# Two token groups of a four-layer decoder trunk take turns behind every mixer, instead of one after the other

### Which function is being tuned?

```python
def swiglu(x, w_in, w_down):
    a = x @ w_in
    gate, up = jnp.split(a, 2, axis=-1)
    return (jax.nn.silu(gate) * up) @ w_down

def trunk(x, ...):
    h = x
    for i in range(4):                      # D_MODEL 1024, D_FF 2816
        g = norm_g[i]
        f = swiglu(rmsnorm(h, g[0]), ffn_w_in[i, 0], ffn_w_down[i, 0])
        h = h + 0.5 * rmsnorm(f, g[1])
        xm = rmsnorm(h, g[2])
        # m = mixer i of xm: 0 Conformer convolution, 1 short gated convolution,
        #     2 chunked gMLP spatial gating, 3 multi-scale causal pooling
        h = h + rmsnorm(m, g[3])
        f = swiglu(rmsnorm(h, g[4]), ffn_w_in[i, 1], ffn_w_down[i, 1])
        h = h + 0.5 * rmsnorm(f, g[5])
    return h
```

### Which lines change?

The order becomes stages. A stage is what one group does from behind one mixer to the end of its next mixer: the second FFN of the layer before, the first FFN of the layer, the mixer. Group 0 and group 1 take stages in turn, and two last stages hold the second FFN of layer 3 of each. When a tile leaves its mixer (`leave`), it is normalised and the normalised rows are written to a DRAM buffer `xd`; its residual rows are written to a DRAM buffer `hd` and the other group's are loaded into the same place (`keep_h`). The other group's normalised tile is read from `xd` by a transposing DMA (`fetch`), as soon as the outgoing group's last row on that tile has been issued. Group 1's input is normalised during the first FFN of group 0 (`early_x`). The weights are loaded twice as before, and their order follows the stages. In layer 3, the down projection ran its last two tiles interleaved, six weight blocks apart (`skew` 6), and the FFN behind the pooling began with four feature pairs; now the tiles run singly and that FFN begins with two. Core of the diff:

```diff
+def stages():
+    out = []
+    for l in range(4):
+        for g in range(NG):
+            out.append((g, (([('f', l - 1, 1)] if l else []) + [('f', l, 0)] + ([('m', l, 0)] if l < 3 else []))))
+    for g in range(NG):
+        out.append((g, [('f', 3, 1)]))
+    return out
+
+
...
+    def fetch(g, t, after):
+        k = t.idx % 4
+        ev = ('xl%d' % k, number())
+        put('fetch', ev, g, t, uniq(after + (turned_to[g, t.idx],) + fetched[k]))
+        fetched[k] = (ev,)
+        xkey[t.idx] = (ev,)
+        arrived.add(t.idx)
+
+    def keep_h(g, g2, t, add, nr, delay, first):
+        yield delay
+        after = (nr,)
+        if g is not None:
+            k = t.idx % 2
+            while k in keeping:
+                yield None
+            keeping.add(k)
+            hp = ('hp%d' % k, number())
+            put('keeph', hp, g, t, (add,))
+            yield 9.0
+            keeping.discard(k)
+            after = (hp, nr)
+        load_h(g2, t, after, first)
+
+    def leave(g, r, t, gk, at0):
+        g2 = 1 - g
+        a = scol()
+        sq = ('sqh',) + r
+        put('sqh', sq, (hkey[t.hs],), t, a, to_junk(sq))
+        rstd(sq, ('powh',) + r, t.P, a, False)
+        yield 3.0
+        while not pools['xmb']:
+            yield None
+        k, f = take('xmb')
+        nr = ('nrm',) + r
+        put('nrm', nr, ('powh',) + r, t, a, k, f, 'gpre' if gk is None else gk[0], (gpre_key(r) if gk is None else gk[1])())
+        ev = ('xt%d' % k,) + r
+        put('keepx', ev, g, t, k, nr)
+        give('xmb', k, ev)
+        turned_to[g, t.idx] = ev
+        S.spawn(('sw', t.idx), keep_h(g, g2, t, ('add',) + r, nr, max(1.0, at0 + 12.0 * t.idx + 14.0 - S.now), r[:2] == (0, 0)))
+
+    def early_x(t, tmp_ev):
+        while not pools['tmp']:
+            yield None
+        k, f = take('tmp')
+        ld = ('st%d' % k, 'early', t.idx)
+        put('earlyx', ld, t, k, f)
+        yield 9.0
+        a = scol()
+        r = ('early', t.idx)
+        sq = ('sqh',) + r
+        put('sqt', sq, ld, k, a, to_junk(sq))
+        rstd(sq, ('powh',) + r, 128, a, False)
+        yield 3.0
+        while not pools['xmb']:
+            yield None
+        x_, fx = take('xmb')
+        nr = ('nrm',) + r
+        put('nrmt', nr, ('powh',) + r, a, k, x_, fx, gpre_key(r)())
+        give('tmp', k, nr)
+        ev = ('xt%d' % x_,) + r
+        put('keepx', ev, 1, t, x_, nr)
+        give('xmb', x_, ev)
+        turned_to[1, t.idx] = ev
 
...
+    def chain(r, t, b, half, out=None):
         yield from post(r, t, b, 'gpost', gpost_key(r), half)
         yield 1.2
-        yield from pre(r, t, 'gpre', gpre_key(r))
-
-    def load_x(g, t, before):
-        ev = ('x%d' % t.hs, g, t.idx)
-        put('loadx', ev, g, t, before)
+        if out is not None and not t.fold:
+            yield from leave(r[0], r, t, None, out)
+        else:
+            yield from pre(r, t, 'gpre', gpre_key(r))
+
+    def load_h(g, t, before, first):
+        ev = ('x%d' % t.hs, g, t.idx, AT.si)
+        put('loadx' if first else 'loadh', ev, g, t, before)
         hkey[t.hs] = ev
 
...
     def chain_last(g, r, t, b):
         yield from post(r, t, b, 'gpost', gpost_key(r), True, final=g)
-        if g + 1 < NG and t.idx == 8:
-            t7 = Tok(7, 128, 2)
-            t7.hs = 8
-            load_x(g + 1, t7, (('add',) + r, ('fsum', 'powp') + r))
-            yield 14.0
-            yield from pre(r, t7, 'gpre', gpre_key(r))
-        elif g + 1 < NG and t.idx < 7:
-            load_x(g + 1, t, (('add',) + r,))
-            yield 9.0
-            yield from pre(r, t, 'gpre', gpre_key(r))
+        if g == 0 and not t.fold:
+            S.spawn(('sw', t.idx), keep_h(None, 1, t, None, ('add',) + r, 1.0, False))
 
     def need(nt):
+        if AT.swapped:
+            for t in nt.taus:
+                if t.fold:
+                    S.need((AT.g, t.idx))
+                else:
+                    S.until(lambda: t.idx in arrived)
+            return
         for t in nt.taus:
-            S.need(t.idx)
-            S.need(t.hs)
+            S.need((AT.g, t.idx))
 
...
+    def tok_rows(site, taus, src, ready, keys, nk, spawn, skew=0, out=False):
         MODE.chain = 'B'
         taus = by_turn(taus)
         WS.slow = S.now + SLOW + sum((2 if t.fold else 4) * (512 / 2400.0 + 0.0025) * len(keys) for t in taus)
@@ -592,6 +692,8 @@
                 S.pump()
             hold(b, b + 1)
             spawn(t, site + (t.idx,), b)
+            if out and not t.fold:
+                fetch(1 - site[0], t, (ev,))
...
+    def ffn_down(g, l, s, taus, spawn, skew=0, out=False):
+        for t in taus:
+            S.until(lambda: ('sw', t.idx) not in S.live)
         tok_rows((g, l, 2 * s), taus, 'gb', lambda kb, t: (gbkey[2 * kb, t.idx], gbkey[2 * kb + 1, t.idx]),
-                 [(g, 'fd', l, s, kb) for kb in range(NQ)], NJ, spawn, skew)
+                 [(g, 'fd', l, s, kb) for kb in range(NQ)], NJ, spawn, skew, out)
 
     def spawn_m(t, r, b):
-        S.spawn(t.idx, chain(r, t, b, False))
+        if not left:
+            left.append(S.now)
+        S.spawn((AT.g, t.idx), chain(r, t, b, False, left[0]))
+
+    left = []
 
     def spawn_f(t, r, b):
-        S.spawn(t.idx, chain(r, t, b, True))
+        S.spawn((AT.g, t.idx), chain(r, t, b, True))
 
...
         pe(0.9, ('dmul',) + r2, 'dmul', ('dmul',) + r2, t, b, uniq(f0 + f1), DV.dwb, fresh('tensor', (cp,) + DV.dwkey))
         DV.dmul = ('dmul',) + r2
+        if not t.fold:
+            fetch(1 - g, t, (('dmul',) + r2,))
         yield 0.9
         sm, wm = w_get((g, 'gpm', 0))
         sf, wf = w_get((g, 'gpf', 0))
@@ -1208,7 +1327,10 @@
 
         yield from post(r2, t, b, sm, gm, False)
         yield 1.2
-        yield from pre(r2, t, sf, gf, 4.0)
+        if t.fold:
+            yield from pre(r2, t, sf, gf, 4.0)
+        else:
+            yield from leave(g, r2, t, (sf, gf), at1)
 
...
+    S.spawn('setup', setup_gen(), 45.0)
+    for t in TAUS[1]:
+        S.spawn(('early', t.idx), early_x(t, None), 36.0 + 9.0 * t.idx)
+
+    plan = stages()
+    for si, (g, items) in enumerate(plan):
+        taus, nts = TAUS[g], NTS[g]
+        for ii, (kind, l, s) in enumerate(items):
+            AT.g, AT.si = g, si
+            AT.swapped = si > 0 and ii == 0
+            out = ii == len(items) - 1 and si + 1 < len(plan)
+            if ii == 1 or ii == 0 and len(items) == 1:
+                left.clear()
+            if kind == 'm':
+                arrived.clear()
+                (mixer_a, mixer_b, mixer_c)[l](g, nts, taus)
+                continue
             r0 = l * 6
-
-            def gains_f0(r0=r0):
-                row_gains(r0 + 1, r0 + 2)
-
-            def gains_f1(r0=r0, l=l, g=g):
-                row_gains(r0 + 5, r0 + 6 if l < 3 else (0 if g + 1 < NG else None))
-
-            if g == 0 and l == 1:
+            prev = plan[si - 1] if AT.swapped else None
+            dprev = prev is not None and prev[1][-1] == ('f', 3, 0)
+
+            def gains(r0=r0, l=l, s=s, g=g, prev=prev, dprev=dprev, first=si == 0):
+                if prev is not None:
+                    for i in range(9):
+                        S.until(lambda: (1 - g, i) not in S.live)
+                if first:
+                    for i in range(8):
+                        S.need(('early', i))
+                if dprev:
+                    o = 1 - g
+                    w_free([(o, 'lo', 0), (o, 'hi', 0)], DV.final, *((('dhs', 0),) if o == 0 else ()))
+                    w_free([(o, 'dwb', 0)], DV.dmul)
+                    w_free([(o, 'gpm', 0)], DV.mul)
+                    w_free([(o, 'gpf', 0)], DV.nrm)
+                if s == 0:
+                    row_gains(r0 + 1, r0 + 2)
+                else:
+                    row_gains(r0 + 5, r0 + 6 if l < 3 else None)
+
+            if g == 0 and (l, s) == (1, 0):
                 S.spawn('dsmp', d_sample_gen(), 45.0)
                 S.spawn('dwgt', d_weight_gen(), 80.0)
-            ffn_in(g, l, 0, nts, 2, gains_f0, begin if l == 0 else None)
-            if g == 0 and l == 1:
+            ffn_in(g, l, s, nts, 2, gains, begin if si == 0 else None, 8 if si == 0 else None)
+            if g == 0 and (l, s) == (1, 0):
                 S.need('dsmp')
                 S.need('dwgt')
-            if l == 0:
+            if si == 0:
                 S.need('setup')
-            if l < 3:
-                ffn_down(g, l, 0, taus, spawn_f)
-                (mixer_a, mixer_b, mixer_c)[l](g, nts, taus)
-                ffn_in(g, l, 1, nts, 2, gains_f1)
+            if (l, s) == (3, 0):
+                arrived.clear()
+                d_prep(g)
+                ffn_down(g, l, s, taus, lambda t, r, b: S.spawn((g, t.idx), chain_d(g, r, t, b)))
+            elif (l, s) == (3, 1):
+                arrived.clear()
+                ffn_down(g, l, s, taus, lambda t, r, b: S.spawn((g, t.idx), chain_last(g, r, t, b)), out=out)
             else:
-                d_prep(g)
```

(126 more changed lines are left out.)

107 lines of the change are left out of this document (52 added, 55 removed).

### Where does the old version spend its time?

How to read it: one execution, slowest core, us unless ns; L and a number is a source line. 1 busy time by engine, 2 the same in 40 slices (tenths; PEclk the granted TensorE clock), 3 DMA queues, 4 the chain that set the end, 5 groups by cost and what they waited for, 6 DMA issues and landing times.

```text
span 4721.4 us, 83135 instructions; the slowest of 8 cores (4688.2 to 4721.4 us)
## 1 busy us (share of the span) xinstructions
PE 4561.9 (97%) x30378; PEld 2714.5 (57%) x30378; DVE 1663.7 (35%) x2577; ACT 1316.6 (28%) x2738; POOL 602.5 (13%) x1099
## 2 busy tenths in 40 slices
PE   8998999999999899998999979999999998999999
PEld 5554656556565465655656556565665654656564
DVE  3245232372322532235232443223723235232522
ACT  3234122242222422224121232222422224121521
POOL 2111111120111210101111011011111112010110
PEclk9998999999999999999999989999999999999999
DMA  9558637264262653623667376373653626435351
GB/s 179 99 116 141 108 69 134 52 120 92 46 119 50 114 90 57 108 46 66 111 133 117 63 135 119 55 125 54 124 92 60 122 57 119 86 61 111 59 105 41
DMA packets 297733, 442.65 MB, mean 94 GB/s; under 512 B 160815, under 2 KB 206063, under 8 KB 297326
## 3 DMA queue, kind: packets, MB, share of 16 engines
q0 software_dynamic: 87840, 319.79, 40.5%
q1 hardware_dynamic: 209502, 117.55, 11.5%
HBM read 705.68 MB, written 18.60 MB: 153 GB/s over the span
## 4 chain that ended last, share of the span: by engine, by line
PE 89%; DMA 3%; DVE 2%; issue 2%; ACT 2%; SPq 1%; POOL 0%; DVEq 0%; ACTq 0%; POOLq 0%
PE ps L1603 28%; PE ps L1586 26%; PE ps L1591 26%; PE ps L1686 4%; PE ps L1704 1%; PE ps L1694 1%; SPq L2406 1%; PE ps L1636 1%; PE ps L1641 1%; DMA big<-wst 1%; DMA big<-xg 1%; DVE big L1961 1%; ACT big L1807 1%; ACT big L1796 1%; DMA big<-big 1%
## 5 line engine op out<-in xcount | busy, mean ns | idle before, releaser
L1603 PE MATMUL ps<-big 128*128 128x512 bf16 (+1 forms) x6800 | 1461.5, 382 | 25.3 <-DVE big L1945 14.2
L1586 PE MATMUL ps<-big 128*128 128x384 bf16 (+4 forms) x8544 | 1446.4, 313 | 12.1 <-DMA big<-big 12.1
L1591 PE MATMUL ps<-big 128*128 128x384 bf16 (+4 forms) x8544 | 1441.8, 312 | 0.2 <-issue 0.2
L1934 DVE TENSOR_TENSOR big<-ps,big 128x384 bf16<-128x384 f32 (+4 forms) x1068 | 555.0, 520 | 1883.5 <-PE ps L1591 1850.7
L1603 PEld LDWEIGHTS ps<-big 128*128 128x128 bf16 (+1 forms) x6800 | 647.1, 99 | 797.1 <-issue 59.7
L1586 PEld LDWEIGHTS ps<-big 128*128 128x128 bf16 x8544 | 832.2, 98 | 448.8 <-issue 23.9
L1591 PEld LDWEIGHTS ps<-big 128*128 128x128 bf16 x8544 | 833.1, 98 | 436.3 <-issue 8.2
L1790 ACT ACTIVATE big<-ps 128x384 f32<-128x384 f32 (+4 forms) x1068 | 491.0, 461 | 1922.8 <-PE ps L1586 1917.6
L2269 POOL DMA_DIRECT2D big<-wst x608 | 325.7, 542 | 2493.2 <-PE ps L1591 2031.9
L2273 POOL TENSOR_TENSOR big<-big 128x1 f32<-128x1 f32 x425 | 258.2, 608 | 1495.7 <-ACT big L1816 1380.4
L1945 DVE TENSOR_TENSOR big<-ps,big 128x1024 f32<-128x1024 f32 x192 | 234.6, 1223 | 524.8 <-ACT big L1796 520.4
(11 more groups left out here) (165 smaller groups left out, 1427.9 us busy)
## 6 DMA issues: line engine op xcount, KB each, us to landing
big<-wst POOLq DMA_DIRECT2D x608, 512.0 KB, 8.9
big<-gains SPq DMA_DIRECT2D x52, 512.0 KB, 6.0
big<-xg SPq DMA_DIRECT2D x48, 284.0 KB, 6.4
big<-xp SPq DMA_DIRECT2D x16, 512.0 KB, 6.2
yp<-big SPq DMA_DIRECT2D x16, 512.0 KB, 3.5
big<-xg SPq DMA_DIRECT2D x16, 283.0 KB, 9.8
xg<-big SPq DMA_DIRECT2D x32, 96.0 KB, 5.5
big<-xgs SPq DMA_DIRECT2D x12, 256.0 KB, 8.5
```

The source lines that it names most:

```text
L1586: m = e.matmul(psb(b)[:, 0:n], lhsT=gv[:, kc, jj * 128:(jj + 1) * 128], rhs=xn[:, kc, nt.sl], start=(kc == 0), stop=(kc == 7))
L1591: m = e.matmul(psb(b + 1)[:, 0:n], lhsT=uv[:, kc, jj * 128:(jj + 1) * 128], rhs=xn[:, kc, nt.sl], start=(kc == 0), stop=(kc == 7))
L1603: m = e.matmul(dst, lhsT=lhs[:, kc, t.sl], rhs=wv[:, k2, hf * 512:(hf + 1) * 512], start=(kc == 0), stop=(kc == nk - 1))
L1934: e.tensor_tensor(out=gb[:, j, nt.sl], in0=psb(b + 1)[:, 0:n], in1=sg[x_][:, 0:n], op=ALU.mult).then_inc(*up(('gb', u)))
```

### How long did it take before?

| | |
|---|---|
| time, median of 3 runs | 4724.62 us |
| span of the profiled execution | 4721.4 us |
| TensorE busy (matmuls) | 4561.9 us, 97% of the span |
| VectorE busy | 1663.7 us, 35% |
| ScalarE busy | 1316.6 us, 28% |
| mean DMA traffic | 94 GB/s |
| queue of the weight loads | 319.79 MB, 40.5% of 16 engines' span |
| queue of the other transfers | 117.55 MB, 11.5% |
| granted TensorE clock, by core | 0.987 to 0.991 |
| spans of the cores | 4688.2 to 4721.4 us |

### What was expected?

The prediction took TensorE to bound the kernel, its matmuls filling 97% of the span. About 47 us removed (32 idle, 15 slowed units) and 4 us added gave 4725 - 47 + 4 = 4682 us, range 4650 to 4730.

### Did it help?

Slower: a run takes 0.66% more time than it did.

The changed kernel took 4754.47 us against 4724.62 us. Its ratio to the kernel before is 1.0066, with a 95% interval of 1.0047 to 1.0085: a small but clear loss, some 30 us.

What follows compares the result with a forecast made beforehand.

Steps and rivals of the forecast that it cites:

- What bounds the kernel: Whole span: TensorE's matmuls fill 97%, so the change can win only where TensorE stands still or runs slowly.
- The idle time removed, 32 us at eight ends: Windows around eight mixer ends: about 40 us idle, some 8 us the mixers' own, leaving 32 us to remove.
- The slowed units, 15 us: FFN units at half speed behind the mixer ends: an estimated 1.9 us at each of eight ends, 15 us removed.
- Behind each of the eight ends the other group stands ready.: At all eight mixer ends the other group's tiles were normalised long before, so all eight count towards the saving.
- What it adds, 4 us: DRAM trips, some 12 MB per turn, should hide under the FFN; sharing VectorE and ScalarE: guessed 0.5 us a turn, 4 us.
- The strongest way to the other side: Added transfers in the one queue delay weights or halo rows at eight turns: 137 us against 47 saved, about 4815 us.

### Why was the prediction wrong?

The forecast was 4682 us, 43 us faster, and the kernel became 30 us slower. The main cause: normalising the second group's input during the first FFN cost TensorE about 28 us there (50 us lost against 22), and the turns behind the two pooling layers, with the interleaved tiles and the four feature pairs dropped, cost 19 us more (48 against 29), while the turns behind the other three mixers gained back about 5. "Lost" is TensorE's idle time plus what a lower clock took from its busy time, as the mean of the eight cores. With the early normalisation alone left out, the loss in the first FFN fell to 23 us, the mean core's span by 25 us and the ratio to the kernel before from 1.0066 to 1.0046; with only the interleaved tiles and the four feature pairs of layer 3 put back the 48 us fell to 41 and the ratio was 1.0048. With both, the lost time was 178 us (173 before), the mean core took 4692.5 us (4699.4 before) and the kernel 4710.27 and 4719.50 us, level with the 4704.07 to 4715.44 of the kernel before in the same session. Across these places lies a second cost, that of the trips of the residual rows through DRAM: with their transfers cut to 16 of 1024 columns, the four cores that kept their clock took 4706.4 us instead of 4726.5.

**What bounds the kernel.** The prediction said that TensorE fills 97% of the span, so that only its idle and slowed time can change. That held in the main: its lost time grew from 173 to 214 us on the mean core. But the work changed too. The prediction named the turns of tiles on TensorE that go and gave them no number; 22 of them went, 13.9 us of busy time, which is enough for the 11 us by which the mean core's span (30 us longer) grew less than its lost time (41).

**The idle time removed, 32 us at eight ends.** This term was mis-sized. It was read from eight windows with 40 us of idle time in them, 8 of which were set aside for the mixers' own waits. Behind the mixers 0 to 2 the idle time in the windows was 23.3 us and fell to 9.9, so the turn took 13.4 us away. The rest sat in the pooling layers' windows and didn't go: it rose from 16.7 to 30.0 us. Over the whole stretches at mixers 0 to 2 the lost time, clock included, fell only from 119 to 114 us, since a part came back inside the mixers. In the profiled cores the waits for the sample rows' halo loads, for one, grew from 4.1 to 13.4 us.

**The slowed units, 15 us.** The mechanism was right where the wait went: behind group 0's first mixer the clock is 1.00 over the window, where it was 0.95. But it works both ways, and the new waits brought slowed halves of their own: 2.72 us three times behind group 0's pooling, where 1.30 is a full-speed half. The window there fell from a granted clock of 0.91 to 0.81. The Trainium skill, TensorE: Matmul & The Clock Gate, section Part 1: The HAM clock gate, has the engine fall back to 1.2 GHz when it is idle and return to 2.4 under work. The trace agrees: 2.72 against 1.30 us is about that ratio, and it comes behind waits of 4.56 and 9.56 us.

**"Behind each of the eight ends the other group stands ready."** This step failed at the pooling layers. The tile was normalised long before, but it still has to be fetched into the place of the outgoing tile, through the same queue and the same DMA engines as everything else. In the changed kernel the last fetch behind group 0's pooling was issued at 3776.05 us, behind the store of an outgoing tile that had only just come through its pooling chain, and TensorE waited 7.16 us for it. With the weights made early by the interleaved tiles, TensorE stood 13.5 and 17.1 us for fetched tiles, and there the chain wasn't the cause: behind group 1's pooling, with the interleaved tiles and the four feature pairs, the fetch was issued 18 us before it was needed and took 33.95 us to land (median of all fetches in the changed kernel 6.0), among eleven weight loads issued within 18 us. And in the changed kernel the weights weren't ready either: TensorE waited 27.5 us for them. The prediction named neither, though the diff took the two measures away that had served both.

**What it adds, 4 us.** Here the two largest terms were missing. The early normalisation appears in the diff and in none of the terms; it cost 28 us. It isn't its busy time that costs, one square and one scaling of 1.1 and 1.3 us a tile, but what it makes others wait for. In the changed kernel the stores of its tiles held back the setup's constants in SyncE's queue by 52 and 69 us, and VectorE stood 14.32 and 11.15 us for them; when the work was moved later, its squares stood at the head of ScalarE's queue for 15.22 and 17.53 us. The second term is the trips through DRAM, of which the prediction said that they should hide under an FFN of over 200 us. They didn't: without most of their bytes the four cores that kept their clock lost 194 us instead of 213, 10 of these 19 us behind the two poolings and 6 in the stretches at the other mixers.

**The strongest way to the other side.** It held that the added transfers in the one queue would hold back weights or halo rows. The kind was right: order in the queue held back the constants, and the trips' bytes held back fetched tiles. The place and the size were wrong: not a wait of 17 us at every turn, and the kernel became 30 us slower instead of 90.

**What stays open.** What causes the other 12 us at the poolings (41 against 29) with layer 3 put back; the trace says the transfers in flight, but no run thins them in that kernel. Nor is it known why the clock fell to 0.81 on four cores of the thinned kernel, so that its gain rests on the other four and not on the ratio.

### What carries over to other kernels?

Before counting on the idle time around a stage's end, take it from the waits of the instructions that the change really frees, and leave out what only lies in the same window. Work that is moved into an "empty" phase is priced by what it can wait for, not by its busy time: in an in-order queue one instruction that waits for a transfer stops all evictions behind it. The same holds for transfers: a fetch that is issued in time still comes late if a burst of weight loads is in flight with it. And where a change removes a tuned pair of measures, such as interleaved tiles and a longer lead, ask which wait each one covered; here either alone was worthless or worse (ratios of 1.0089 and 1.0109, against 1.0066), and together they gave back 16 us behind group 0's pooling, at 9 us behind group 1's.

### What did the runs show of the hardware?

At 113 GB/s a core on average (94 before) the DMA engines look far from full, and yet single transfers depend on what flies beside them. A burst of eleven weight loads landed after 13.4 us (median) where little else was moved, and after 25.1 us beside the new trips through DRAM, in a stretch of 48 us in which the engines moved 174 GB/s and were busy throughout; a transposing fetch in that stretch took 34 us instead of 6, and even its issue held SyncE for 13.08 us. Such waits differ from core to core: behind group 0's pooling, in the kernel with the early normalisation left out, two cores waited 15.6 and 16.8 us for a fetched tile, while the mean loss of the eight cores there was only 3 us above the changed kernel's. A kernel that is timed by its slowest core pays for that spread.
